# Norm and turn of the latent blocks inside the last feed-forward products, and a router in four column groups

## The chip, the cores and the metric

One core of a Trainium2 chip. The metric is the device time of one execution in microseconds (us), the median of the runs. Engines: PE (TensorE), DVE (VectorE), ACT (ScalarE), POOL (GpSimd), SP (SyncE, which issues most transfers).

## The reference, cut to what matters

Two layers over 256 latent tokens and 256 context tokens of width 1024. Each layer: norm, modulation, token mixing (attention and a gating part that share one input and one output projection), a gated residual of the normed result; then norm, modulation, a feed-forward, and again a gated residual of the normed result. Layer 0's feed-forward is dense and runs on both streams; layer 1's is a mixture of 8 experts, two per token, on the latent stream alone.

```python
f_lat = modulate(rmsnorm(x_lat, pre_ffn_g[l]), ms[3], ms[4])
y_lat = swiglu(f_lat, ...)                       # l = 0; moe_swiglu for l = 1
x_lat = x_lat + ms[5] * rmsnorm(y_lat, post_ffn_g[l])
h_lat = modulate(rmsnorm(x_lat, pre_mix_g[l]), ms[0], ms[1])   # next layer
p_lat = h_lat @ w_in[l]
# moe_swiglu
logits = t @ router_w
top_v, top_i = top_k(logits, 2); top_w = softmax(top_v)
y = sum over e of gates[:, e:e+1] * swiglu(t, w1[e], w3[e], w2[e])
```

## The kernel before

Tokens lie in four blocks of 128 rows: 0 and 1 latent, 2 and 3 context. Each engine has its own hand-written program, and semaphores order the engines; what stands earlier in an engine's program runs earlier on it. Every large product is made of three fp32r products (`mm3`): weights and activations are split into a rounded part (`_hi`) and the rest (`_lo`). Weights come in units of 128 x 1024 through a ring of 8 raw buffers (12 in the expert stage) that SP fills in plan order; ACT writes `w_hi` and DVE subtracts to `w_lo`, in a ring of four (`SPL`). A unit's slot comes free when PE has counted it in `unit_used`; the raw buffer comes free when `lo_done` counts the unit. `split_upto(s)` on ACT or DVE means: bring this engine's part of all units up to s up to date. On DVE it also takes the units of adaLN weights that follow in the plan (`acc`).

The dense feed-forward ends with the second half (`n2 = 1`) of the down projection of the last group: per block of tokens, three units, 18 products into bank 4 + b. DVE adds each block's sum into `y0` (`ffn_add`, L1824), ACT squares it (`ffn_square`, L1307), DVE multiplies latent blocks by the gate (`ffn_gates`, L1794) and POOL the context blocks (L594). Then mean, root and update of `xs` (`post_mean_pair`, `post_root_pair`, `update`, L1804, L1313, L1810, L1865), two blocks at a time, and layer 1's norm: `pre_square`, `pre_mean`, `pre_root`, `pre_scale` (L1242, L1754, L1246, L1759 and L1760), which writes `xn`. PE turns `xn` (`turn_block`, L710) into PSUM banks that `pair_at` names: 4 to 7 for the latent pair, 6, 7, 2, 3 for the context pair. ACT modulates each of the eight 128-column pieces (`modulate_pair`, L1264), DVE splits it (`split_pair`, L1783 and L1784), and `project_after_ffn` begins layer 1's input projection, first column block 0 (latent only, units f to f+3), then column block 1 (all four blocks, f+4 to f+7). `norm_after_ffn` on ACT and on DVE holds the order of all of this by hand.

The router comes after layer 1's mixing. PE turns the two normed blocks (`turn_h`, L698, with warming products L689 ahead of each), ACT modulates the eight pieces (`modulate_h`, L1299), and eight matmuls (16 instructions, L1062) make the logits of 8 experts for 256 tokens. DVE copies them, PE turns them to tokens by experts (L1068), and `route` on DVE finds the two best, their mask (L2068), ranks and rows. PE then gathers the first expert's rows (L1088), and the experts follow: 672 units, six products each.

Of the kernel before, what the change touches and what calls it, by code (L numbers as in the profile page):

```python
# [25 lines left out]
P = 128  # L26
# [179 lines left out]
def program(nc, x, ctx, ada_w, ada_b, post_mix_g, post_ffn_g, w_in, w_out,  # L206
# [6 lines left out]
    with ExitStack() as stack:  # L213
# [80 lines left out]
        rw = place("rw", [P, KD, NE], F32, H + 28672)  # L294
# [229 lines left out]
        def _(pool):  # L524
# [77 lines left out]
            pool.dma_start(rw[:, :, :], router_w[0].rearrange("(k p) e -> p k e", p=P)).then_inc(sg("ws in"), 16)  # L602
# [22 lines left out]
        def _(pe):  # L625
# [65 lines left out]
            def turn_h(key, nb, ks=range(KD)):  # L691

                for b in range(nb):
                    if key == "ffn1":
                        keep_warm(12 if b else 6, ps[:, 7, P * b:P * b + P])
                    pe.wait_ge(sg("xn " + key), b + 1)
                    for k in ks:
                        m = pe.transpose(ps[:, hT_bank(key, k), P * b:P * b + P], xn[:, b, P * k:P * k + P], ident)  # L698
                        if b == nb - 1:
                            m.then_inc(sg("hT ps " + key), 1)  # L700

            def turn_block(key, b):
# [4 lines left out]
                for k in range(KD):  # L707
                    if key == "mix1" and b == 0 and k == 4:
                        pe.wait_ge(sg("y sum"), 2 * NB * len(groups))
                    m = pe.transpose(pair_at(key, b // 2, k)[:, P * (b % 2):P * (b % 2) + P], xn[:, b, P * k:P * k + P], ident)  # L710
                    if b % 2:
                        m.then_inc(sg("hT ps " + key), 1)

            def project_after_ffn():
# [13 lines left out]
                turn_block("mix1", 0)  # L728
                turn_block("mix1", 1)
# [263 lines left out]
            def ffn():  # L993
                for g, (c0, gc) in enumerate(groups):
# [18 lines left out]
                    for n2 in range(2):  # L1013
# [43 lines left out]
            def route():  # L1057

                pe.wait_ge(sg("ws in"), 16 * 3)
                for k in range(KD):  # L1060
                    pe.wait_ge(sg("hT32 ffn1"), k + 1)
                    m = pe.matmul(ps[0:NE, 0, 0:NLAT * P], rw[:, k, :], hT32_late[:, k, 0:NLAT * P], start=(k == 0), stop=(k == KD - 1))  # L1062
                m.then_inc(sg("logits"), 1)
                for tb in range(NLAT):
                    if tb:
                        pe.wait_ge(sg("logits"), 2)
                        for half in range(NLAT):
                            m = pe.transpose(ps[:, half, 0:NE], by_expert[0:NE, half, :], ident[0:NE, 0:NE])  # L1068
# [137 lines left out]
        def _(act):  # L1206
# [84 lines left out]
            def modulate_h(key, l, which, nb):  # L1291

                for k in range(KD):
# [15 lines left out]

            def post_root_pair(p):  # L1310

                act.wait_ge(sg("ms pf0"), p + 1)
# [7 lines left out]
            def norm_after_ffn():  # L1320

                first = first_units["mix1"]
                ffn_square(1, 0)
                ffn_square(1, 1)
                post_root_pair(0)
                pre_square("mix1", 1, 0, 0)
# [4 lines left out]
                split_upto(first + 1)  # L1331
                modulate_pair("mix1", 1, 0, 0, range(2))
                ffn_square(1, 3)
                modulate_pair("mix1", 1, 0, 0, (2, 3))
                post_root_pair(1)
# [3 lines left out]
                modulate_pair("mix1", 1, 0, 0, (6, 7))  # L1339
                pre_square("mix1", 1, 0, 2)  # L1340
                split_upto(first + 4)
# [3 lines left out]
                split_upto(first + 5)  # L1345
                modulate_pair("mix1", 1, 0, 1, range(4))
                split_upto(first + 6)
# [233 lines left out]
            modulate_h("ffn1", 1, 1, NLAT)  # L1581
# [29 lines left out]
        def _(dve):  # L1611
# [144 lines left out]
            def pre_scale(key, b):  # L1756
# [3 lines left out]
                dve.tensor_scalar(xn[:, b, :], xs[:, b, :], st[:, 12 + b:13 + b], None, ALU.mult).then_inc(sg("xn " + key), 1)  # L1760
# [45 lines left out]

            def post_root_pair(p):

                dve.wait_ge(sg("rt pf0"), p + 1)
# [16 lines left out]
            def norm_after_ffn():  # L1826
# [3 lines left out]
                post_root_pair(0)  # L1830
                last = len(groups) - 1
                update(0)
                update(1)
                pre_mean("mix1", 0)
                ffn_add(last, 1, 2)
                pre_scale("mix1", 0)
                pre_mean("mix1", 1)
                split_upto(first + 1)
                pre_scale("mix1", 1)
                ffn_add(last, 1, 3)  # L1840
                part_columns(FFN_SUM[12 * last + 2 * groups[last][1]], 1)
                split_pair("mix1", 0, (0, 1))
                post_mean_pair(1)
                split_pair("mix1", 0, (2, 3))
# [3 lines left out]
                split_pair("mix1", 0, (6, 7))  # L1848
                post_root_pair(1)
                update(2)  # L1850
                update(3)
                split_upto(first + 4)
                pre_mean("mix1", 2)
                pre_scale("mix1", 2)
                pre_mean("mix1", 3)
                pre_scale("mix1", 3)
                split_upto(first + 5)
                split_pair("mix1", 1, range(4))
                split_upto(first + 6)
# [151 lines left out]
            def ffn():  # L2011
                for g, (c0, gc) in enumerate(groups):
# [16 lines left out]
                    for n2 in range(2):  # L2029
# [6 lines left out]
                        for b in range(NLAT if ends and n2 else NB):  # L2036
                            ffn_add(g, n2, b)
                            if ends and n2:
                                ffn_gates(1, (b,))
                        if ends and n2:  # L2040
                            post_mean_pair(0)
                        elif ends:
                            ffn_gates(0, (0, 1))

            def route():
# [9 lines left out]
                dve.tensor_copy(by_expert[0:NE, :, :], ps[0:NE, 0, 0:NLAT * P].rearrange("e (t n) -> e t n", t=NLAT)).then_inc(sg("logits"), 1)  # L2055
                dve.wait_ge(sg("logits"), 3)
                link(dve.tensor_copy(lg.rearrange("p (t e) -> p t e", e=NE), ps[:, 0:NLAT, 0:NE]))
# [5 lines left out]
                for tb in range(NLAT):  # L2063
                    for j in range(2):
                        link(dve.tensor_scalar(oh[:, j, tb, :], iota[:, 0:8], idf[:, 8 * tb + j:8 * tb + j + 1], None, ALU.is_equal))
                    dve.tensor_tensor(rs[:, 80 + tb:81 + tb], mx[:, 8 * tb + 1:8 * tb + 2], mx[:, 8 * tb:8 * tb + 1], ALU.subtract)\
                        .then_inc(sg("gap"), 1)
                dve.tensor_tensor(mask_r[:, :], rs[:, 48:64], rs[:, 64:80], ALU.add).then_inc(sg("mask"), 1)  # L2068
                dve.wait_ge(sg("ranks"), 1)
# [139 lines left out]
            for i in range(2):  # L2209
                split_lo(NS0 + i, expert_raw(i), NS0 + i + 1)  # L2210
# [81 lines left out]
```

## Time and profile before

| | |
|---|---|
| median of 3 runs | 1770.16 us (1768.92 to 1771.59) |
| profiled execution, own time | 1770.16 us |
| its span, first to last instruction | 1768.4 us |
| PE busy in the span | 1710.3 us (97%) |
| DVE, ACT, POOL busy | 1407.9, 1105.9, 79.0 us |
| mean granted clock of TensorE | 0.994 |
| experts and what follows them | from 805 us on |

An L number is a line of the kernel. Matmuls overlap in the pipeline, so a busy PE is not PE at its peak. A row of the instructions in order of time gives start, duration, engine, line, operation, output<-inputs, shape, count, and in brackets the engine's idle time just before it with what ended it. Several instructions of one kind in a row are merged into one row.

### The profile page before, as it was taken

The page shows a single profiled execution, that of the slowest core. Times are in us where ns is not written, and L with a number is a line of the kernel's source. Part 1 is how long each engine was busy: PE and PEld are TensorE (multiplying, and loading weights), DVE is VectorE, ACT ScalarE, POOL GpSimd, SP SyncE. Part 2 cuts the span into 40 slices and gives each one's busy share as a digit, 9 for nine tenths or more (in the row PEclk, how much of TensorE's full clock was granted, in tenths as well). Part 3 has the DMA queues.
Part 4 walks back from the last instruction along what each step waited for, and adds up shares of the span by engine and source line. Part 5 has one row for each costly group of instructions (what it writes and reads, how often), then busy time and mean ns, then how long its engine had stood idle before and what let it go on. Part 6 is the DMA issues. An engine that isn't in the chain of part 4 may idle for free.

```text
span 1768.4 us, 24362 instructions
## 1 busy us (share of the span) xinstructions
PE 1710.3 (97%) x8054; PEld 1385.4 (78%) x8054; DVE 1407.9 (80%) x1654; ACT 1105.9 (63%) x1414; POOL 79.0 (4%) x95
## 2 busy tenths in 40 slices
PE   7998899999999989999999999999999999999997
PEld 4866778888788867677888888888888888888885
DVE  4847667475664578758999999999999999999998
ACT  4436553222222353656888888888888888888886
POOL 0113000000010000401000000000000000000001
PEclk9999999999999999999999999999999999999999
DMA  9848636354574438248999999999999999999995
GB/s 347 282 141 311 221 104 200 110 173 138 165 224 135 141 90 297 85 168 296 388 370 383 389 363 395 380 373 392 370 383 389 362 395 382 371 393 373 379 381 192
DMA packets 229457, 505.28 MB, mean 286 GB/s; under 512 B 16320, under 2 KB 47168, under 8 KB 229104
## 3 DMA queue, kind: packets, MB, share of 16 engines
q1 hardware_dynamic: 225152, 492.78, 78.0%
q0 software_dynamic: 4224, 11.47, 2.2%
q8 instruction: 45, 0.74, 0.2%
q14 instruction: 36, 0.29, 0.1%
HBM read 497.34 MB, written 19.96 MB: 293 GB/s over the span
## 4 chain that ended last, share of the span: by engine, by line
PE 90%; DVE 5%; ACT 2%; issue 1%; DMA 1%; SPq 1%; DVEq 0%; ACTq 0%
PE ps L627 28%; PE ps L629 27%; PE ps L628 27%; PE ps L1146 1%; DMA raw<-in_ada_w 1%; PE ps L927 1%; DVE w_lo L1625 1%; PE ps L891 1%; PE ps L915 0%; PE ps L654 0%; ACT w_hi L1224 0%; PE ps L674 0%; DVE hT_lo L1784 0%; PE ps L1115 0%; ACT pr L1430 0%
## 5 line engine op out<-in xcount | busy, mean ns | idle before, releaser
L1625 DVE TENSOR_TENSOR w_lo<-raw,w_hi 128x1024 fp32r<-128x1024 f32 x570 | 685.2, 1225 | 177.3 <-ACT w_hi L1224 150.2
L1528 ACT ACTIVATE w_hi<-raw 128x1024 fp32r<-128x1024 f32 x448 | 473.0, 1061 | 100.2 <-PE ps L629 100.2
L627 PE MATMUL ps<-w_hi,he_hi 128*128 128x512 f32 x896 | 353.6, 395 | 0.8 <-DVE w_lo L1625 0.8
L629 PE MATMUL ps<-w_hi,he_lo 128*128 128x512 f32 x896 | 349.5, 390 | 0.0
L628 PE MATMUL ps<-w_lo,he_hi 128*128 128x512 f32 x896 | 348.9, 389 | 0.0
L1625 DVE TENSOR_TENSOR w_lo<-raw_more,w_hi 128x1024 fp32r<-128x1024 f32 x224 | 273.5, 1225 | 30.9 <-ACT w_hi L1528 12.3
L1528 ACT ACTIVATE w_hi<-raw_more 128x1024 fp32r<-128x1024 f32 x224 | 237.8, 1063 | 50.7 <-PE ps L629 50.7
L1224 ACT ACTIVATE w_hi<-raw 128x1024 fp32r<-128x1024 f32 x122 | 128.3, 1061 | 202.1 <-PE ps L629 185.7
L629 PEld LDWEIGHTS ps<-w_hi,he_lo 128*128 128x128 f32 x896 | 168.2, 188 | 35.8
L627 PEld LDWEIGHTS ps<-w_hi,he_hi 128*128 128x128 f32 x896 | 168.3, 188 | 34.5 <-DVE w_lo L1625 1.2
L628 PEld LDWEIGHTS ps<-w_lo,he_hi 128*128 128x128 f32 x896 | 168.4, 188 | 33.7
L627 PE MATMUL ps<-w_hi,ae_hi 128*128 128x512 f32 x448 | 175.8, 392 | 0.0
L629 PE MATMUL ps<-w_hi,ae_lo 128*128 128x512 f32 x448 | 174.5, 389 | 0.0
L628 PE MATMUL ps<-w_lo,ae_hi 128*128 128x512 f32 x448 | 174.3, 389 | 0.0
L627 PE MATMUL ps<-w_hi,hT_hi 128*128 128x512 f32 x368 | 149.0, 405 | 9.2 <-ACT proj L1439 3.6
L629 PE MATMUL ps<-w_hi,hT_lo 128*128 128x512 f32 x368 | 144.5, 393 | 0.0
L628 PE MATMUL ps<-w_lo,hT_hi 128*128 128x512 f32 x368 | 144.3, 392 | 0.0
L627 PE MATMUL ps<-hT_hi,w_hi 128*128 128x512 f32 x352 | 137.5, 391 | 1.0 <-DVE hT_lo L1784 1.0
L629 PE MATMUL ps<-hT_hi,w_lo 128*128 128x512 f32 x352 | 137.0, 389 | 0.0
L628 PE MATMUL ps<-hT_lo,w_hi 128*128 128x512 f32 x352 | 137.0, 389 | 0.0
L1642 DVE SCALAR_TENSOR_TENSOR acc<-raw,cstat,acc 128x1024 f32<-128x1024 f32 x84 | 105.2, 1279 | 1.7
L627 PEld LDWEIGHTS ps<-w_hi,hT_hi 128*128 128x128 f32 x368 | 69.5, 189 | 42.1 <-issue 17.8
(269 smaller groups left out, 2004.7 us busy)
## 6 DMA issues: line engine op xcount, KB each, us to landing
raw<-in_moe_w SPq DMA_DIRECT2D x448, 512.0 KB, 6.2
raw_more<-in_moe_w SPq DMA_DIRECT2D x224, 512.0 KB, 6.0
raw<-in_ada_w SPq DMA_DIRECT2D x96, 512.0 KB, 4.5
raw<-in_ffn_w SPq DMA_DIRECT2D x66, 512.0 KB, 4.4
raw<-in_w_in SPq DMA_DIRECT2D x40, 512.0 KB, 6.1
raw<-in_w_out SPq DMA_DIRECT2D x16, 512.0 KB, 6.0
yrows<-in_x SPq DMA_DIRECT2D x9, 512.0 KB, 16.4
xe<-xrows SPq DMA_DIRECT2D x7, 512.0 KB, 6.4
```

The costliest lines, as they stand in the source:

```text
L627: pe.matmul(o, lh, rh, start=start, stop=False)
L628: pe.matmul(o, lh, rl, start=False, stop=False)
L629: return pe.matmul(o, ll, rh, start=False, stop=stop)
L891: m = pe.matmul(scores(l, t)[:, m_, :], qT[l][HD * m_:HD * m_ + HD, h, P * b:P * b + P], kT[HD * m_:HD * m_ + HD, h, k0:512], start=True, ...
L927: m = pe.matmul(ps[:, BANK_O, 0:P], wT[:, i % 2, P * kb:P * kb + P], proj[:, kb0 + kb, 2 * DA + P * h:2 * DA + P * h + P], start=(kb == 0) ...
L1146: m = pe.transpose(ps[:, 4 + s % 2, P * j:P * j + P], ae32[:, s % 2, P * j:P * j + P], ident)
L1224: act.activation(w_hi[:, u.s % SPL, :], raw_at(u.k), ACT.Copy).then_inc(hi_done, 1)
L1528: act.activation(w_hi[:, s % SPL, :], expert_raw(i), ACT.Copy).then_inc(hi_done, 1)
L1625: dve.tensor_tensor(w_lo[:, s_ % SPL, :], src, w_hi[:, s_ % SPL, :].bitcast(F32), ALU.subtract)\
L1642: ins = dve.scalar_tensor_tensor(out=total, in0=raw_at(u.k), scalar=cstat[:, k, r:r + 1], in1=total, op0=ALU.mult, op1=ALU.add)
```

## The change

Hand-over from the feed-forward to layer 1. Block 0 and block 1 are each added, squared, gated, averaged, updated and normed by themselves (`post_mean(b)`, `post_root(b)`); the context pair still goes together. PE turns block 0 ahead of the last block's 18 products and block 1 ahead of the last six of them. The latent pair's turned pieces go into banks 4, 5, 2, 3 and the context pair's into 6, 7, 2, 3. ACT's modulation of the third and later pieces waits until the last product has run. Column block 1 runs its latent half for all four units first, with the turns of blocks 2 and 3 after the second and the third unit, and then its context half. ACT and DVE split unit f+7 inside `norm_after_ffn`.

Router. DVE modulates the odd pieces, between its subtractions of the first and the second expert unit; ACT the even ones. `rw` is widened to 32 columns (POOL clears it first, at another place in SBUF), and the eight matmuls go to four column groups of 32, piece k to group k mod 4. The turned logits are 128 wide and DVE sums the four groups with one reduction. DVE writes `xn` of block 1 in two halves, with a wait on PE for each. The four comparisons for the choices become one, and the two score gaps one subtraction behind the mask.

```diff
@@ pair_at
-                bank = (6, 7, 2, 3)[k // 2] if p else 4 + k // 2
+                bank = ((4, 5, 2, 3), (6, 7, 2, 3))[p][k // 2]
@@ gpsimd
-            pool.dma_start(rw[:, :, :], router_w[0].rearrange("(k p) e -> p k e", p=P)).then_inc(sg("ws in"), 16)
+            link(pool.memset(rw[:, :, :], 0.0))
+            pool.dma_start(rw[:, :, 0:NE], router_w[0].rearrange("(k p) e -> p k e", p=P)).then_inc(sg("ws in"), 16)
@@ tensor: project_after_ffn
-                turn_block("mix1", 0)
-                turn_block("mix1", 1)
...
-                for i in range(2):
-                    pe.wait_ge(lo_done, us[i].s + 1)
-                    part(1, us[i], i, (0, 1))
-                    if i == 0:
-                        turn_block("mix1", 2)
-                        turn_block("mix1", 3)
                 for i, u in enumerate(us):
-                    if i >= 2:
-                        pe.wait_ge(lo_done, u.s + 1)
-                    part(1, u, i, (2, 3) if i < 2 else range(NB)).then_inc(unit_used, 1)
+                    pe.wait_ge(lo_done, u.s + 1)
+                    part(1, u, i, (0, 1))
+                    if i in (1, 2):
+                        turn_block("mix1", i + 1)
+                for i, u in enumerate(us):
+                    part(1, u, i, (2, 3)).then_inc(unit_used, 1)
@@ tensor: ffn
                             for b in range(NB):
+                                if b == NB - 1:
+                                    turn_block("mix1", 0)
                                 for i, u in enumerate(us):
...
+                                    if b == NB - 1 and i == len(us) - 1:
+                                        turn_block("mix1", 1)
                                     m = product(i, b)
@@ tensor: route
-                    pe.wait_ge(sg("hT32 ffn1"), k + 1)
-                    m = pe.matmul(ps[0:NE, 0, 0:NLAT * P], rw[:, k, :], hT32_late[:, k, 0:NLAT * P], start=(k == 0), stop=(k == KD - 1))
+                    pe.wait_ge(sg("hT32 odd ffn1" if k % 2 else "hT32 ffn1"), k // 2 + 1)
+                    q = k % 4
+                    m = pe.matmul(ps[32 * q:32 * q + 32, 0, 0:NLAT * P], rw[:, k, :], hT32_late[:, k, 0:NLAT * P], start=(k < 4), stop=(k >= 4),
+                                  tile_position=(0, 32 * q))
@@ scalar: norm_after_ffn (after)
                 ffn_square(1, 0)
+                post_root(0)
+                pre_square("mix1", 1, 0, 0)
                 ffn_square(1, 1)
                 pre_root("mix1", 0)
+                post_root(1)
                 pre_square("mix1", 1, 0, 1)
                 pre_root("mix1", 1)
+                split_upto(first + 1)
                 ffn_square(1, 2)
                 modulate_pair("mix1", 1, 0, 0, range(2))
+                act.wait_ge(unit_used, first)
                 modulate_pair("mix1", 1, 0, 0, (2, 3))
...
@@ vector: norm_after_ffn (after)
+                ffn_add(last, 1, 0)
+                ffn_gates(1, (0,))
+                post_mean(0)
+                post_root(0)
                 update(0)
+                part_columns(FFN_SUM[12 * last + 2 * groups[last][1]], 1)
+                ffn_add(last, 1, 1)
+                pre_mean("mix1", 0)
+                pre_scale("mix1", 0)
+                ffn_gates(1, (1,))
+                post_mean(1)
+                post_root(1)
                 update(1)
                 ffn_add(last, 1, 2)
                 pre_mean("mix1", 1)
+                pre_scale("mix1", 1)
                 split_upto(first + 1)
+                split_pair("mix1", 0, range(4))
                 split_upto(first + 2)
                 split_pair("mix1", 0, (4, 5))
+                ffn_add(last, 1, 3)
                 split_upto(first + 3)
                 split_pair("mix1", 0, (6, 7))
+                post_mean_pair(1)
+                split_upto(first + 4)
                 post_root_pair(1)
                 update(2)
+                split_upto(first + 5)
                 update(3)
...
@@ vector: route and ahead of it
-                    for j in range(2):
-                        link(dve.tensor_scalar(oh[:, j, tb, :], iota[:, 0:8], idf[:, 8 * tb + j:8 * tb + j + 1], None, ALU.is_equal))
...
+                link(dve.tensor_tensor(oh, iota[:, 0:NE].unsqueeze(1).unsqueeze(1).to_broadcast([P, 2, NLAT, NE]), best, ALU.is_equal))
...
-            for i in range(2):
-                split_lo(NS0 + i, expert_raw(i), NS0 + i + 1)
+            split_lo(NS0, expert_raw(0), NS0 + 1)
+            for k in range(1, KD, 2):
+                dve.wait_ge(sg("hT ps ffn1"), k + 1)
+                dve.tensor_scalar(hT32_late[:, k, 0:NLAT * P], ps[:, hT_bank("ffn1", k), 0:NLAT * P], mod_a[:, 1, 1, k, 0:1],
+                                  mod_b[:, 1, 1, k, 0:1], ALU.mult, ALU.add).then_inc(sg("hT32 odd ffn1"), 1)
+            split_lo(NS0 + 1, expert_raw(1), NS0 + 2)
             route()
```

## Rows read from the trace of the kernel before

**Rows 1.** Stages: from:to, length, busy us of each engine, clock, DMA share, GB/s.
```profile
632.00:660.00 28.00, 21.54 (x108) 17.23 (x106) 22.95 (x49) 16.20 (x31) 3.39 (x3) 1.00 0.35 104
660.00:700.00 40.00, 40.00 (x189) 33.16 (x187) 38.62 (x49) 14.21 (x21) 0.00 (x0) 1.00 0.80 275
...
920.00:1040.00 120.00, 120.00 (x549) 99.40 (x548) 111.59 (x102) 98.21 (x104) 0.00 (x0) 1.00 1.02 381
```

**Rows 2.** Waits from 805 us on: who, for whom, us in total, times, longest.
```profile
ACT w_hi L1528 <- PE ps L629: 150.9, 523, 0.5
```

**Rows 3.** PE in order of time: start us, us, instruction, idle before.
```profile
615.19 0.47 PE L627 MATMUL ps<-w_hi,at_hi 128*128 128x512 f32 x1
...
631.63 0.60 PE L710 MATMUL ps<-cst,xn 128*128 128x128 f32 x4
635.77 1.53 PE L710 MATMUL ps<-cst,xn 128*128 128x128 f32 x12 [3.55 <-DVE y L1824]
638.26 0.47 PE L627 MATMUL ps<-w_hi,hT_hi 128*128 128x512 f32 x1 [0.96 <-DVE hT_lo L1784]
...
651.31 0.50 PE L627 MATMUL ps<-w_hi,hT_hi 128*128 128x512 f32 x1 [1.85 <-DVE w_lo L1625]
```

**Rows 4.** DVE in order of time, end of the feed-forward.
```profile
620.21 0.67 DVE L1824 TENSOR_TENSOR y<-y,ps 128x512 f32<-128x512 f32 x1
...
625.21 0.69 DVE L1794 TENSOR_TENSOR y<-y,gg 128x512 f32<-128x512 f32 x1 [0.86 <-ACT sgf L1307]
625.82 0.15 DVE L1804 TENSOR_TENSOR st<-st 128x2 f32<-128x2 f32 x1
...
626.64 2.61 DVE L1865 SCALAR_TENSOR_TENSOR xs<-y,st,xs 128x1024 f32<-128x1024 f32 x2
...
637.36 0.29 DVE L1783 CAST hT_hi<-hT 128x256 fp32r<-128x256 f32 x1 [1.09 <-ACT hT L1264]
637.69 0.43 DVE L1784 TENSOR_TENSOR hT_lo<-hT,hT_hi 128x256 fp32r<-128x256 f32 x1
...
638.70 1.25 DVE L1804 TENSOR_TENSOR st<-st 128x2 f32<-128x2 f32 x1
```

**Rows 5.** ACT in order of time, the same stretch.
```profile
636.77 1.02 ACT L1264 ACTIVATE hT<-ps,mod_b,mod_a 128x256 f32<-128x256 f32 x2 [3.99 <-PE ps L710]
```

**Rows 6.** POOL in order of time, the same stretch.
```profile
638.47 1.46 POOL L594 TENSOR_TENSOR y<-y,gg 128x512 f32<-128x512 f32 x1 [5.30 <-ACT sgf L1307]
```

**Rows 7.** DVE in order of time, layer 1's projection.
```profile
665.79 1.22 DVE L1625 TENSOR_TENSOR w_lo<-raw,w_hi 128x1024 fp32r<-128x1024 f32 x1
...
703.20 1.23 DVE L1625 TENSOR_TENSOR w_lo<-raw,w_hi 128x1024 fp32r<-128x1024 f32 x1 [2.82 <-ACT w_hi L1224]
```

**Rows 8.** PE in order of time, router.
```profile
789.94 3.70 PE L1062 MATMUL ps<-hT,rw 128*8 128x256 f32 x16
...
797.73 0.27 PE L1076 MATMUL ps<-mask_r,ones_r 128*128 128x8 f32 x1 [1.76 <-DVE mask_r L2068]
...
799.39 6.35 PE L1088 MATMUL ps<-perm,hrow 128*128 128x128 f32 x32 [0.56 <-DVE perm L2073]
```

**Rows 9.** DVE in order of time, router and the mixing ahead of it.
```profile
778.46 1.28 DVE L1865 SCALAR_TENSOR_TENSOR xs<-zmix,st,xs 128x1024 f32<-128x1024 f32 x1
...
781.65 0.75 DVE L1760 TENSOR_SCALAR xn<-xs,st 128x1024 f32<-128x1024 f32 x1
...
794.92 0.17 DVE L2057 COPY rs<-ps 128x16 f32<-128x16 f32 x1 [0.76 <-PE ps L1068]
...
796.29 0.50 DVE L2065 TENSOR_SCALAR rs<-cst,rs 128x8 f32<-128x8 f32 x2
```

**Rows 10.** ACT in order of time, router.
```profile
789.23 3.76 ACT L1299 ACTIVATE hT<-ps,mod_b,mod_a 128x256 f32<-128x256 f32 x8 [0.48 <-PE ps L698]
```

**Rows 11.** PE in order of time, first adaLN sums, in four column groups.
```profile
40.03 1.07 PE L647 MATMUL ps<-raw,cstat 128*32 128x256 f32 x16
```

**Rows 12.** PE by stages of 2 us: busy, clock, DMA share, GB/s.
```profile
798.00:800.00 2.00, 1.44 (x7) 0.50 0.00 0
```

More of the change, by code:

```diff
@@ L1067, in route @@
                         for half in range(NLAT):
-                            m = pe.transpose(ps[:, half, 0:NE], by_expert[0:NE, half, :], ident[0:NE, 0:NE])
+                            m = pe.transpose(ps[:, half, 0:P], by_expert[:, half, :], ident)
                         m.then_inc(sg("logits"), 1)
@@ L1289, in modulate_first, with modulate_h @@
                         split_upto(first + k // 2 + 1)
-            def modulate_h(key, l, which, nb):
-                for k in range(KD):
+            def modulate_h(key, l, which, nb, ks):
+                for k in ks:
                     if k == 0:
@@ L1339, in norm_after_ffn @@
                 modulate_pair("mix1", 1, 0, 0, (6, 7))
+                ffn_square(1, 3)
+                split_upto(first + 4)
+                post_root_pair(1)
+                split_upto(first + 5)
                 pre_square("mix1", 1, 0, 2)
-                split_upto(first + 4)
+                split_upto(first + 6)
                 pre_root("mix1", 2)
@@ L1580, in _ @@
                 split_expert_unit(i, 0, 0)
-            modulate_h("ffn1", 1, 1, NLAT)
+            modulate_h("ffn1", 1, 1, NLAT, range(0, KD, 2))
             for i in range(2, AHEAD + 1):
@@ L1759, in pre_scale @@
                 link(dve.reciprocal(st[:, 12 + b:13 + b], st[:, 8 + b:9 + b]))
-                dve.tensor_scalar(xn[:, b, :], xs[:, b, :], st[:, 12 + b:13 + b], None, ALU.mult).then_inc(sg("xn " + key), 1)
+                for o in ((slice(0, 512), slice(512, D)) if key == "ffn1" and b else (slice(0, D),)):
+                    dve.tensor_scalar(xn[:, b, o], xs[:, b, o], st[:, 12 + b:13 + b], None, ALU.mult).then_inc(sg("xn " + key), 1)
             def prenorm(key, nb, update):
@@ L1805, in post_mean_pair, with post_mean, post_root @@
                 dve.tensor_scalar(st[:, o], st[:, o], 1.0 / D, EPS, ALU.mult, ALU.add).then_inc(sg("ms pf0"), 1)
+            def post_mean(b):
+                o, q = slice(20 + b, 21 + b), slice(16 + b, 17 + b)
+                dve.wait_ge(sg("ss pf0"), NB + b + 1)
+                link(dve.tensor_tensor(st[:, o], st[:, q], st[:, o], ALU.add))
+                dve.tensor_scalar(st[:, o], st[:, o], 1.0 / D, EPS, ALU.mult, ALU.add).then_inc(sg("ms pf0"), 1)
+            def post_root(b):
+                dve.wait_ge(sg("rt pf0"), b + 1)
+                link(dve.reciprocal(st[:, 28 + b:29 + b], st[:, 24 + b:25 + b]))
+                dve.wait_ge(sg("z pf0"), 3 + b)
             def post_root_pair(p):
-                dve.wait_ge(sg("rt pf0"), p + 1)
+                dve.wait_ge(sg("rt pf0"), p + 2)
                 link(dve.reciprocal(st[:, 28 + 2 * p:30 + 2 * p], st[:, 24 + 2 * p:26 + 2 * p]))
@@ L2035, in ffn @@
                         ends = g == len(groups) - 1
-                        for b in range(NLAT if ends and n2 else NB):
+                        if ends and n2:
+                            continue
+                        for b in range(NB):
                             ffn_add(g, n2, b)
[L2038 to L2042, printed above, removed]
+                        if ends:
                             ffn_gates(0, (0, 1))
@@ L2054, in route @@
                 dve.wait_ge(sg("logits"), 1)
-                dve.tensor_copy(by_expert[0:NE, :, :], ps[0:NE, 0, 0:NLAT * P].rearrange("e (t n) -> e t n", t=NLAT)).then_inc(sg("logits"), 1)
+                dve.tensor_copy(by_expert[:, :, :], ps[:, 0, 0:NLAT * P].rearrange("p (t n) -> p t n", t=NLAT)).then_inc(sg("logits"), 1)
                 dve.wait_ge(sg("logits"), 3)
-                link(dve.tensor_copy(lg.rearrange("p (t e) -> p t e", e=NE), ps[:, 0:NLAT, 0:NE]))
+                by_quarter = ps[:, 0:NLAT, 0:P].rearrange("p t (q e) -> p t e q", q=4)[:, :, 0:NE, :]
+                link(dve.tensor_reduce(lg.rearrange("p (t e) -> p t e", e=NE), by_quarter, AX.X, ALU.add))
                 for tb in range(NLAT):
```

42 lines of the change are left out of this document (15 added, 27 removed).

## The prediction

> **What bounds the kernel now.** I read the table of stages first, then the waits of the expert stage, then the instructions in order of time around the two places that the diff touches. In the expert stage PE is busy all of the time and the clock is full [rows 1]; the ACT instructions that prepare weights wait 523 times there for PE and never for a transfer [rows 2]. So PE paces everything behind 805 us, and whatever starts it earlier moves the end by as much. The diff touches no expert work. It touches two places ahead of it where PE stands still.
>
> The first is the hand-over from the feed-forward to layer 1: between 632 and 660 us PE works 21.5 of 28 us [rows 1]. The last 72 products run from 615.19 to 631.6 us, 0.228 us apart, and then PE waits three times: 3.55 us inside the transposes of block 0 (for an addition into y whose PSUM bank the next transpose needs), 0.96 us until the first products, and 1.85 us for the weights of unit f+4 (f is layer 1's first projection unit) [rows 3]. Together 6.4 us. The first two gaps are a chain of DVE and ACT steps that begins when a block's y is complete; the third is DVE, which did the context blocks' update before that unit's subtraction.
>
> The second is the router: ACT makes eight modulated columns, 0.47 us apart, and PE's 16 logit matmuls take 3.70 us behind it [rows 8, 10]; later PE waits 1.76 us for DVE's expert mask [rows 8].
>
> **The hand-over, step by step.** Per block the chain is: addition to gate product 1.53 us (0.67 and the wait of 0.86 for ACT's square), gate product to update 1.43 us [rows 4]; update to xn 3.19 us and xn itself 0.75 us, both taken from the same steps after layer 1's mixing, where no other work lies between [rows 9]. The change does not move the first link: DVE is held by a subtraction until 620.21 us [rows 4].
> - Block 0: 620.21 + 1.53 + 1.43 + 3.19 = 626.4 us. The new order puts block 1's addition and its square on ACT before block 0's root; I add 0.55, up to 0.86 (that same wait). xn is done at 627.2 to 628.0, I take 627.7. PE has finished blocks 0 to 2 (54 of the 72 products) at 615.2 + 54 x 0.228 = 627.5. So PE waits 0 to 0.5 us before the eight transposes (0.11 us each, from 1.53 for 12 [rows 3]).
> - Block 1: its gate product follows block 0's xn: 627.6 + 1.43 + 3.19 + 0.75 = 633.0. PE is through the transposes and 12 products at 627.7 + 0.9 + 2.74 = 631.3, so it waits about 1.7 us with the last six products behind the transposes. They end at 633.0 + 0.9 + 1.4 = 635.3.
> - First products: modulation to product took 1.49 us [rows 3, 5]. ACT first prepares f+1 and squares block 2, so it modulates at about 633.5, during the last product; products could start at 635.0, that is at once at 635.3. But POOL's gate product of a context block (1.46 us) falls here now. Before, a DVE addition of two columns that began inside one lasted 1.25 us instead of 0.15, to within 0.02 us of POOL's end [rows 4, 6]. Held like that, the first product comes at 636.1.
>
> By rows alone I put the start at 635.7, against 638.26: 2.6 us won, bounds 2.2 and 2.9. The Trainium skill, "SBUF — State Buffer", "SBUF: two separate sides", says that DVE and GpSimd take the shared port pair as an exclusive lock for a whole instruction. The 1.25 us of [rows 4] agrees. By that rule the cast and the subtraction of the first column both wait behind POOL, which gives the start at 636.1 us, and by it the sum would be 1763.8 us.
>
> - The gap for f+4: from 635.7 the four first units (48 products) end at 646.6. Between 633.0 and then DVE has four weight subtractions at 1.23 [rows 7], eight cast-and-subtract pairs at 0.29 + 0.43 [rows 4], the last addition 0.67 and small steps: about 11.8 us of 13.6, at worst 14.7 with two holds by POOL. The context blocks' updates now come after it. The 1.85 us go, at worst 0.8 of them stays.
>
> Sum here: 2.6 + 1.85 = 4.5 us, bounds 3.2 and 5.2. No product or transpose is added or removed, so PE's work stays. **What is late next:** units f+4 to f+7 stay in the four-slot ring until their context half, so f+8 has to wait for f+4's: 646.6 + four latent halves and two turns (48 x 0.228 + 2 x 0.9) + one context half (12 x 0.228) = 662.1, and about 1.2 for ACT's part, as long as DVE's. It is split at 663.3 instead of 665.79 us. From there DVE works without a pause to 700.3 and then waits 2.82 us for ACT [rows 1, 7]. It gets 2.5 us earlier by itself and has 2.8 of slack, so up to 5.3 us of an earlier PE pass are not held up; 4.5 aren't. Attention then moves as a whole.
>
> **The router.** DVE now makes the odd four columns, ACT the even four.
> - ACT ends at 789.23 + 4 x 0.47 = 791.1 instead of 793.0 [rows 10]. A DVE step on 256 PSUM columns isn't in the trace; for 512 the addition to y takes 0.67, for two columns an addition takes 0.15 [rows 4]: those are the ends; I take 0.40 (one PSUM source, half the columns). Four end at about 791.0 (789.9 to 792.0).
> - Four column groups: 16 matmuls of the same 256 columns in such groups took 1.07 us [rows 11] against 3.70 in one. Logits end at about 792.0 instead of 793.6. Without overlap they would end at 793.5, with nothing won.
> - DVE now does the second weight subtraction and the constants behind its columns: 791.0 + 1.2 + 0.5 = 792.6. It, not PE, sets the next step. Logits to the step on the turned logits took 1.28 us [rows 8, 9], so it comes at 793.5 to 793.9 instead of 794.92: 1.3 us, bounds 0 and 1.5. The transposes are 128 wide instead of 8, the copy becomes a small reduction: 0.05.
> - The four comparisons and two subtractions ahead of the mask (796.29 to 797.50, the mask 0.23 ahead of PE's start [rows 8, 9]) become one comparison of 32 columns, about 0.2. 1.0 us won, 0.9 to 1.1.
>
> Sum 2.3, bounds 0.9 and 2.6. At nothing I put: the halves of xn(1), one more DVE start, hidden behind the warming matmuls that PE does in that time; POOL's clearing of the router weights, which delays their load by less than POOL's 1.46 us [rows 6], while block 1's chain of 3.19 + 0.75 us and its transposes lie between the load and its use. Uncovered, each would cost what it lasts: 0.1 and at most 1.5.
>
> **Total.** 4.5 + 2.3 = 6.8 us off the profiled execution's 1770.16, which is also the median of the runs: 1763.4 us. About 0.2% (3.5 us) is what a measurement can tell here.
>
> **Rivals.**
> 1. The clock stays up in the router. PE's clock is at half from 798 us on [rows 12], after 4.1 us in which PE had only transposes and a 1.76 us wait; the 32 gather matmuls then take 6.35 us [rows 8]. The stretch shrinks to 3.4 us (792.0 to 795.4). For: in the hand-over PE stood longer and the clock stayed full [rows 1]. Against: nothing in the trace says which length decides. At full clock the gather would take about half, some 2.7 us less: 1760.7.
> 2. DVE becomes the bound of the hand-over: xn(1) or f+8 late by 2 us. For: DVE is busy 38.6 of 40 us from 660 to 700 [rows 1], the chain has a dozen changes of engine, POOL can hold DVE twice. The hand-over then yields 2.5: 1765.4.
> 3. The change doesn't pay, since transfers pace the experts: DMA engines are occupied throughout there [rows 1]. Then time saved ahead is waited for later: 1770. Against: [rows 2].
> 4. Slower: block 0's transposes now stand ahead of block 3's 18 products in PE's queue. If xn(0) is late by d, all of PE is late by d. Beyond d = 6.8 the whole gain is gone, beyond 10.3 the kernel is measurably slower; d = 11 gives 1774.4. The chain above would have to last 17 us instead of 7; only holds by POOL stretch it, and POOL's product for block 2 starts after xn(1).
>
> **Chances.** The sum as worked, 1761.8 to 1764.9: 0.50; rival 1: 0.20; rival 2, 1764.9 to 1766.6: 0.16; rival 3, or half the gain eaten elsewhere: 0.11; rival 4: 0.03. The range of 1759.6 to 1766.8 leaves out rivals 3 and 4 and reaches to the ends of 1 and 2. Faster 0.86, same 0.11, slower 0.03.
>
> **What would show it.** Hand-over: the waits between 627 and 660 us add up to some 2 us, one of about 1.7 ahead of block 1's transposes, none for f+4; layer 1's scores start 4.5 us earlier. Router: logits within 2.5 us, the mask 2.3 us earlier relative to the transposes ahead of it. Expert stage: the same length. It is wrong if a wait of several us stands ahead of block 0's transposes, if DVE's pause ahead of f+15 (the 2.82 us) is gone and the scores wait for it, or if the clock in the router differs.

## The result, and the profile after

The changed kernel takes 1759.09 us (median of 6 runs, 1756.79 to 1760.88), the kernel before 1768.76 us in the same comparison (6 runs, 1765.28 to 1771.59): ratio 0.9944, 95% interval 0.9934 to 0.9955. That is 9.7 us where 6.8 were forecast, and 0.5 us below the end of the range. The profiled execution has a span of 1756.4 us and an own time of 1758.24 us; TensorE's mean granted clock is 0.998 in it, against 0.994.

Stages of the changed kernel, columns as in [rows 1]:

```profile
632.00:660.00 28.00, 27.30 (x130) 22.20 (x129) 26.33 (x51) 17.80 (x33) 3.92 (x3) 1.00 0.57 178
660.00:700.00 40.00, 38.63 (x187) 31.35 (x189) 36.83 (x42) 16.95 (x24) 0.00 (x0) 1.00 0.74 253
920.00:1040.00 120.00, 120.00 (x548) 99.39 (x548) 111.04 (x102) 98.29 (x103) 0.00 (x0) 1.00 1.03 380
```

In the hand-over PE (TensorE) now works 27.3 of 28 us; before it was 21.5. The expert stage is what it was. From 660 to 700 us PE shows idle time only because attention has moved into that stretch.

PE in order of time, end of the feed-forward (the last 72 products start at 613.77 us, 1.42 us earlier than in [rows 3], ahead of any code that changed):

```profile
626.20 1.09 PE L710 MATMUL ps<-cst,xn 128*128 128x128 f32 x8
...
631.41 1.10 PE L710 MATMUL ps<-cst,xn 128*128 128x128 f32 x8 [1.36 <-DVE xn L1771]
634.48 0.47 PE L628 MATMUL ps<-w_hi,hT_hi 128*128 128x512 f32 x1 [0.58 <-DVE hT_lo L1795]
```

Two waits are left of the three in [rows 3], 1.94 us in place of 6.4. Block 0's transposes start with no wait, and none stands ahead of unit f+4. DVE and POOL in that stretch:

```profile
632.57 1.30 DVE L1794 CAST hT_hi<-hT 128x256 fp32r<-128x256 f32 x1
...
634.25 0.29 DVE L1794 CAST hT_hi<-hT 128x256 fp32r<-128x256 f32 x1
...
662.64 1.23 DVE L1635 TENSOR_TENSOR w_lo<-raw,w_hi 128x1024 fp32r<-128x1024 f32 x1 [1.60 <-ACT w_hi L1226]
```

```profile
632.01 1.71 POOL L594 TENSOR_TENSOR y<-y,gg 128x512 f32<-128x512 f32 x1 [14.22 <-ACT sgf L1309]
```

The first cast lasts 1.30 us and ends 0.15 us after POOL's gate product; the next one lasts 0.29.

The router, PE first, then DVE and ACT:

```profile
781.48 1.90 PE L1063 MATMUL ps<-hT,rw 128*32 128x256 f32 x16
...
787.06 0.27 PE L1078 MATMUL ps<-mask_r,ones_r 128*128 128x8 f32 x1 [0.99 <-DVE mask_r L2095]
...
788.54 5.44 PE L1090 MATMUL ps<-perm,hrow 128*128 128x128 f32 x32 [0.76 <-DVE perm L2101]
```

```profile
780.80 1.90 DVE L2240 TENSOR_SCALAR hT<-ps,mod_a,mod_b 128x256 f32<-128x256 f32 x4 [0.15 <-PE ps L700]
...
785.17 0.22 DVE L2087 TENSOR_REDUCE rs<-ps 128x16 f32<-128x64 f32 x1 [0.53 <-PE ps L1070]
...
786.60 0.19 DVE L2094 TENSOR_TENSOR rs<-cst,rs 128x32 f32<-128x32 f32 x1
```

```profile
780.77 1.93 ACT L1301 ACTIVATE hT<-ps,mod_b,mod_a 128x256 f32<-128x256 f32 x4 [0.48 <-PE ps L700]
```

Against [rows 8], the logits take 1.90 us for 3.70, the mask's wait is 0.99 for 1.76, and the gather takes 5.44 for 6.35.

Cut into stretches between instructions that both kernels have, the two profiled spans differ by 12.0 us, 2.3 more than the medians do:

| stretch on PE | before | after | won |
|---|---|---|---|
| start to the first of the last 72 products | 615.19 | 613.77 | 1.42 |
| to layer 1's first product | 23.07 | 20.71 | 2.36 |
| to its first scores | 63.14 | 60.96 | 2.18 |
| to the router's first warming product | 82.44 | 79.94 | 2.50 |
| to the first logit product | 6.10 | 6.10 | 0 |
| to the mask's product | 7.79 | 5.58 | 2.21 |
| to the gather (its first matmul) | 1.66 | 1.48 | 0.18 |
| to the first expert product | 6.11 | 5.19 | 0.92 |
| from there to the end | 962.9 | 962.7 | 0.2 |

The lines with changed code win 4.54 and 2.21 us: the forecast was 4.5 and 2.3. The rest, 1.42 + 2.50 + 0.18 + 0.92 us, lies where both kernels run the same instructions. There the granted clock differs. Before (first fence) and after (second), columns as in [rows 1], the clock is the third number from the end; 0.50 is half clock, and a value between 0.50 and 1.00 is a stretch that is partly at half:

```profile
110.00:115.00 5.00, 3.58 (x9) 2.87 (x10) 2.63 (x6) 2.38 (x9) 2.22 (x5) 0.68 0.02 2
740.00:750.00 10.00, 6.60 (x41) 5.72 (x40) 7.50 (x21) 7.77 (x17) 4.61 (x8) 0.83 0.16 53
750.00:760.00 10.00, 7.46 (x42) 6.79 (x43) 5.08 (x16) 4.76 (x13) 0.00 (x0) 0.82 0.01 2
790.00:800.00 10.00, 7.68 (x43) 4.53 (x43) 4.79 (x28) 6.82 (x11) 0.00 (x0) 0.89 0.34 105
800.00:810.00 10.00, 10.00 (x51) 9.23 (x51) 5.50 (x15) 4.76 (x7) 4.43 (x4) 0.76 0.71 261
```

```profile
110.00:115.00 5.00, 3.49 (x18) 2.61 (x22) 2.73 (x6) 2.69 (x10) 2.12 (x5) 1.00 0.02 2
740.00:750.00 10.00, 6.09 (x48) 5.43 (x48) 5.42 (x16) 5.56 (x16) 0.05 (x1) 1.00 0.17 52
750.00:760.00 10.00, 9.62 (x45) 7.76 (x46) 9.02 (x18) 6.21 (x11) 0.00 (x0) 1.00 0.65 231
790.00:800.00 10.00, 9.46 (x46) 8.14 (x45) 6.41 (x17) 6.52 (x9) 4.45 (x4) 0.84 0.82 291
```

One and the same mixing product of layer 1's attention, before and then after, shows both of the clock's levels (1.2 and 2.4 GHz); the wait ahead of it is the same:

```profile
750.10 2.05 PE L874 MATMUL ps<-proj,wsT 128*128 128x128 f32 x8 [1.57 <-DVE proj L1916]
```

```profile
743.27 1.13 PE L870 MATMUL ps<-proj,wsT 128*128 128x128 f32 x8 [1.57 <-DVE proj L1947]
```

The wait ahead of layer 0's products, too, is the same in both, and what follows it is not. Before (first two rows) and after:

```profile
111.42 0.50 PE L627 MATMUL ps<-w_hi,hT_hi 128*128 128x512 f32 x1 [1.66 <-ACT proj L1439]
...
112.54 0.63 PE L627 MATMUL ps<-w_hi,hT_hi 128*128 128x512 f32 x1
```

```profile
111.51 0.50 PE L628 MATMUL ps<-w_hi,hT_hi 128*128 128x512 f32 x1 [1.66 <-ACT proj L1449]
...
112.32 0.39 PE L628 MATMUL ps<-w_hi,hT_hi 128*128 128x512 f32 x1
```

So the theory to test is: the change's own work won what was forecast, and the other 2.9 us are stretches at half clock that the kernel before has in most executions and the changed one in few (Theory 1). The rival is that the change wins them itself (Theory 2).

### The profile page after: what moved, and what is told of

Same layout as the page of the kernel before. It is cut to its first block, busy times and chain, and to the rows that moved or that the text cites. A ratio compares the mean times of both kernels' runs of the same rounds, so it can differ in the third digit from the quotient of the medians.

```text
span 1756.4 us, 24367 instructions
## 1 busy us (share of the span) xinstructions
PE 1703.8 (97%) x8054; PEld 1381.1 (79%) x8054; DVE 1410.5 (80%) x1658; ACT 1104.6 (63%) x1411; POOL 80.0 (5%) x96
## 4 chain that ended last, share of the span: by engine, by line
PE 90%; DVE 5%; ACT 2%; issue 1%; DMA 1%; SPq 0%; DVEq 0%; ACTq 0%
PE ps L628 28%; PE ps L630 28%; PE ps L629 28%; PE ps L1148 1%; DVE w_lo L1635 1%; PE ps L887 1%; PE ps L923 1%; DMA raw<-in_ada_w 1%; PE ps L911 0%; PE ps L655 0%; PE ps L675 0%; PE ps L749 0%; PE ps L1117 0%; ACT pr L1440 0%; ACT w_hi L1226 0%
```

## The experiments

All ratios are to the kernel before, run on the same chip in the same comparison.

**The two kernels again, and each half of the change alone.** The diff falls apart into the hand-over (order of work on PE, ACT and DVE, banks, norms by block) and the router (column groups, shared modulates, one comparison).

> The kernel before, unchanged, as the yardstick. Theory 1 (the part of the gain that the sum does not hold, 2.9 us, is the clock: stretches at half clock fall in or out by chance from one execution to the next): its median lies within 2 us of 1768.8, its single executions spread over 4 to 7 us, and in its profile the half-clock stretches (about 110 us, about 748 us, about 800 us) are not all the ones of the first profile. Theory 2 (the change itself keeps the clock up): the spread is below 2 us and the same three stretches are there.

> The hand-over of the change alone, with the router of before. Theory 1: 4.5 us faster than before (ratio 0.9975), since from the last 72 products to layer 1's first scores it gains 4.5 us and nothing behind that changes but by chance. Theory 2: 7 us (0.996), as the attention behind it keeps its clock because it begins earlier.

> The router of the change alone, with the hand-over of before. Theory 1: 2.4 us faster than before (ratio 0.9987): logits to mask 2.2 us shorter, the gather about as before. Theory 2: 4 to 5 us (0.9975), as the shorter wait ahead of the gather lets it run at full clock for longer.

> The changed kernel again, on the chip of the other three. Theory 1: the gain is the sum of the two parts, 6.9 us within 1.5 us (0.9961), and its profile has half-clock stretches that the first one has not. Theory 2: 9.7 us (0.9945), with no half-clock stretch in layer 1's attention.

| kernel | median us | ratio, interval | profile: clock under 0.97 in the 10 us from |
|---|---|---|---|
| before again | 1770.26 | 1.0005 [0.9995, 1.0016] | 20, 110, 740, 750, 790, 800 |
| hand-over alone | 1763.04 | 0.9970 [0.9959, 0.9982] | 740, 790 |
| router alone | 1767.14 | 0.9989 [0.9980, 0.9998] | 630, 740, 750, 790 |
| changed again | 1758.13 | 0.9947 [0.9933, 0.9961] | none |

These four don't decide between the theories. The router alone came out as Theory 1 has it: 0.9975, Theory 2's number, lies outside its interval. The interval of the hand-over alone holds both numbers. The changed kernel again came out at Theory 2's 0.9947 with no half clock in layer 1's attention; Theory 1's 0.9961 lies outside. And the kernel before showed its three stretches once more, where Theory 1 had expected others, but its runs spread over 7.3 us, where Theory 2 had expected less than 2.

The stretches of the table above repeat to 0.1 us wherever the clock is the same: the hand-over alone wins 2.36 + 2.17 us, the router alone 2.21. The 0.18 us ahead of the gather is clock as well: the hand-over alone, with the old router, takes 1.49 us there. As times the halves give 6.5 and 2.4 us under this comparison's 1769.52, more for the hand-over than its 4.5; its runs also have a mean clock of 0.9953, those of the router alone and of the kernel before 0.9930. The time follows that clock: of the 28 runs of the kernel before, 10 at 0.991 have a median of 1770.8 us, 9 at 0.993 1769.2, 4 at 0.995 1766.9 and 4 at 0.996 1765.7. The changed kernel at 0.996 takes 1759.2 us (3 runs of the first comparison; 1760.0 with the one run of this comparison). At an equal clock that is 5.8 to 6.5 us apart. Over all 70 runs of the kernel before whose clock is on record and the 12 of the changed one, a straight line of time against mean clock falls by 0.96 us per 0.001, and the two kernels lie 6.6 us apart on it (95%: 6.0 to 7.3), which is near the forecast for the work. The gather of the changed kernel took 3.81 us this time, at full clock, and its first expert product followed it after 3.57 us instead of 5.19:

```profile
788.50 3.81 PE L1090 MATMUL ps<-perm,hrow 128*128 128x128 f32 x32 [0.76 <-DVE perm L2101]
```

The hand-over alone and the changed kernel have the same instructions on PE up to the router, and yet the one profile shows half clock at 740 us and the other doesn't. What falls at such a place differs between executions of one kernel too: the runs of the kernel before have mean clocks from 0.990 to 0.997. But the kernel counts as well: 0.996 or more is on record for 10 of 70 runs of the kernel before, 5 of 11 of the hand-over alone and 11 of 12 of the changed kernel.

**Products in the waits.** Constant products that nobody reads, put into the waits ahead of the stretches at half clock, in the kernel before and in the changed one:

```diff
+ if l == 0 and f == 2:                      # projection inside layer 0's attention
+     keep_warm(12, ps[:, BANK_W, 0:P])
  pe.wait_ge(sg("proj%d" % l), proj_n[l][2] + c)
...
+ if l and t == n:                           # 14, 12 and 10 in layer 1's tail
+     keep_warm(14, ps[:, 0, 0:P])
...
+ keep_warm(12, ps[:, 3, P:2 * P])           # 7 in the changed kernel
  pe.wait_ge(sg("mask"), 1)
...
+ keep_warm(4, ps[:, 0, 256:256 + P])
  pe.wait_ge(sg("perm"), NLAT)
```

> The kernel before, with products of a constant that nobody reads put into waits of TensorE: 12 ahead of the projection's third step in layer 0 (the 1.66 us before 111.42), 14, 12 and 10 in the tail of layer 1's attention (1.93, 1.57 and 1.36 us), 12 and 4 in the router's waits for the mask and the permutation (1.76 and 0.56 us). Theory 1 (the 2.9 us that the change won beyond the forecast are TensorE's clock, which falls behind such waits in most executions of before and in few of the changed kernel): the rows behind these waits stay at 0.40 us, mean clock 0.997 or more against 0.993, gather 3.5 to 3.9 us against 6.35, time about 1764.5 us (1763.5 to 1766), 3 to 5.5 us under before. Theory 2 (the change itself lifts the clock, or took the 2.9 us elsewhere): clock and time stay within 1 us of before. Rival 3 (the added products only delay the chain): 0.5 to 2 us slower.

> The changed kernel with the same products in the same waits (7 in place of 12 ahead of the mask, since that wait is 0.99 us now). Theory 1: mean clock 0.997 to 0.998, time 1757 to 1758.5, 0 to 2 us under the changed kernel; and the distance to the kernel before with the same products is 6.3 to 7.0 us, the forecast for the code alone. Theory 2: the distance stays at 9.5 to 11 us.

Before with them: 1769.05 us, 0.9992 [0.9983, 1.0001]. Changed with them: 1762.28, 0.9952 [0.9938, 0.9965]. The clock stayed up in all three places in both kernels, and the mean clock of the runs was 0.9955 for the kernel before (0.9925 to 0.9937 without the products) and 0.9974 for the changed one (0.9963 and 0.9975 without), but no time was won and the changed kernel lost 3 to 4 us. I had taken a product for 0.12 us. In the changed kernel's trace 14 of them are 28 matmuls and outlast the wait of 1.93 us by over a microsecond:

```profile
741.78 3.29 PE L690 MATMUL ps<-cst 128*128 128x128 f32 x28
744.91 0.60 PE L915 MATMUL ps<-cst,pr 128*128 128x128 f32 x4
```

In the kernel before the time lost on the chain was about what the clock gave, in the changed one it was more: from the scores to the router's first warming product it takes 82.48 us instead of 79.94. The third rival named there gave the reason, though only the changed kernel got slower by it. It was a fault of the experiment, which was made again with half the products (6; 6, 5, 4; 6 or 3; 2).

> The kernel before with half the constant products of the run before: 6 in layer 0's wait of 1.66 us, 6, 5 and 4 in the tail of layer 1's attention, 6 and 2 in the router. One of them is two matmuls and took 0.235 us in that run's rows (28 matmuls, 3.29 us), not the 0.12 us it was sized by, so that run's products were longer than the waits and the chain paid for them; these are 1.41 us in 1.66, 1.41 in 1.93, 1.18 in 1.57, 0.94 in 1.36, 1.41 in 1.76 and 0.47 in 0.56. Theory 1 (the clock in dips behind these waits): dips gone as there, without the delay: mean clock 0.995 or more, time 1764 to 1766.5 us, 2.5 to 5 us under before. Theory 2 (these dips cost nothing in the time of the whole): 1768 to 1769.5 us.

> The changed kernel with the same halved products (3 ahead of the mask, 2 ahead of the permutation). Theory 1: mean clock 0.997 or more, 1757 to 1758.5 us, and 6.3 to 7.2 us under the kernel before with the same products. Theory 2: the distance to that one is 9 to 11 us.

Before with half of them: 1765.46 us, 0.9979 [0.9970, 0.9988], so 3.5 us under the kernel before (1768.98). Changed: 1758.04, 0.9941 [0.9928, 0.9955], not to be told from the changed kernel without them (0.9944 and 0.9947). The distance between the two is 7.4 us by the medians and 6.7 by the ratios, no longer the 9.7 to 11.4 seen without them. Theory 1 had put it at 6.3 to 7.2 and the changed kernel's mean clock at 0.997 or more, which was 0.9966; Theory 2 had 9 to 11. The intervals of the two ratios leave some 3 us to either side of 6.7, so the times alone would not exclude 9. The stretches do: with no line of the change in it, the filled kernel before takes in the places at issue what the changed kernel takes.

| stretch on PE | before | before, half the products | changed |
|---|---|---|---|
| start to the first of the last 72 products | 615.19 | 613.77 | 613.77 |
| layer 1's first scores to the router's first warming product | 82.44 | 79.96 | 79.94 |
| gather to the first expert product | 6.11 | 3.60 | 5.19 (3.57 in the second profile) |

So the gain beyond the forecast is half clock that the changed kernel doesn't have, and filling the waits gives it to the kernel before too. That the changed kernel comes without most of it in nearly every run, as Theory 2 has it, is also so; by what, no run here shows. The places in the kernel before, filled and at full clock (the gather took 6.35 us in [rows 8]):

```profile
743.16 1.50 PE L689 MATMUL ps<-cst 128*128 128x128 f32 x12
745.16 0.66 PE L919 MATMUL ps<-cst,pr 128*128 128x128 f32 x4 [0.50 <-ACT wT L1422]
...
748.28 1.13 PE L876 MATMUL ps<-proj,wsT 128*128 128x128 f32 x8 [0.45 <-DVE proj L1926]
...
795.70 3.84 PE L1098 MATMUL ps<-perm,hrow 128*128 128x128 f32 x32
```

In that profile the clock fell in the old hand-over instead, where nothing had been filled and PE waits 3.55 us; the change takes that place away:

```profile
630.00:640.00 10.00, 5.54 (x26) 4.28 (x25) 7.25 (x19) 5.15 (x12) 3.48 (x3) 0.79 0.18 54
640.00:650.00 10.00, 10.00 (x40) 8.13 (x39) 8.76 (x16) 4.85 (x9) 0.00 (x0) 0.87 0.44 131
```

It cost 0.48 us there (63.62 instead of 63.14 us from the first product to the scores), where about as much half clock cost 2.5 us between 740 and 760 us. So an equal mean clock is not an equal loss, and the line of time against clock above is rough: by its clock this kernel's time lies 2.3 us below the line of the kernel before.

**GpSimd's gate product later.** In the changed kernel PE's 0.58 us before the first product stands behind the cast of 1.30 us under POOL's product. The first edit moves that product behind two split columns, the second moves block 3's as well:

```diff
  pool.wait_ge(sg("ss pf0"), NB * half + b + 1)
+ if half and b == 2:                        # second kernel: if half:
+     pool.wait_ge(sg("hT mix1"), 2)         #     ..., 2 if b == 2 else KD
  pool.tensor_tensor(y, y, gg[...], ALU.mult)
```

> The changed kernel, with GpSimd's last-but-one gate product (1.71 us at 632.01) held until two columns of the first latent pair are split. If the 1.30 us of VectorE's first cast is its wait for GpSimd: that cast takes 0.29 us, TensorE's 0.58 us before the first product falls to 0.1 or less, the first product comes 0.5 us earlier, a later cast (third to fifth column) takes 1.2 to 1.5 us instead with no wait of TensorE behind it; time 0.4 to 0.6 us less at equal clock. Rival (the cast waits for something else): 1.30 and 0.58 stay, time the same.

> Both edits on the changed kernel: products in the waits and GpSimd's product late. If both reasons hold: 1756.5 to 1758 us, 0.4 to 0.6 us under the changed kernel with the products alone. If neither: the time of the changed kernel.

> The changed kernel with both of GpSimd's last gate products late: block 2's behind the second split column, as in the run before, and block 3's behind the eighth. With block 2's alone the first product came 0.75 us earlier, and the wait came back as 0.74 us ahead of the last columns, behind the cast of 1.39 us under GpSimd's second product. If that second lock is what gave it back: both waits under 0.2 us, the first scores 0.5 to 0.8 us earlier than in the changed kernel, time 0.4 to 0.8 us less at equal clock. Rival: block 3's product now ends last for the gates of the context pair, whose split comes 1 us or more later; the gain is lost there, time the same or up to 0.5 us more.

Block 2's alone: 1758.53 us, 0.9942 [0.9928, 0.9955]; with the oversized products of above: 1762.89, 0.9962 [0.9949, 0.9976]; both blocks' late: 1758.74, 0.9951 [0.9938, 0.9965]. None differs from its base, but an interval of some 2.4 us to either side cannot tell the 0.4 to 0.8 us expected; the stages can. DVE of the first, then POOL and PE:

```profile
632.46 0.29 DVE L1796 CAST hT_hi<-hT 128x256 fp32r<-128x256 f32 x1
...
634.42 1.05 DVE L1796 CAST hT_hi<-hT 128x256 fp32r<-128x256 f32 x1 [0.54 <-ACT hT L1268]
...
640.70 1.39 DVE L1796 CAST hT_hi<-hT 128x256 fp32r<-128x256 f32 x1
```

```profile
634.02 1.30 POOL L596 TENSOR_TENSOR y<-y,gg 128x512 f32<-128x512 f32 x1 [16.34 <-DVE hT_lo L1797]
640.49 1.46 POOL L596 TENSOR_TENSOR y<-y,gg 128x512 f32<-128x512 f32 x1 [5.17 <-ACT sgf L1311]
```

```profile
642.70 0.47 PE L630 MATMUL ps<-w_hi,hT_hi 128*128 128x512 f32 x1 [0.74 <-DVE hT_lo L1797]
```

The first cast is 0.29 us, so it was POOL that held it, and the first product comes 0.76 us earlier in its stretch (19.95 for 20.71 us). But PE then waits 0.74 us for the last columns, behind the cast under POOL's other product, and the scores come 0.2 us later than in the changed kernel. With both late, DVE and PE show the wait further back, and a weight subtraction is held instead of a cast:

```profile
644.53 2.33 DVE L1637 TENSOR_TENSOR w_lo<-raw,w_hi 128x1024 fp32r<-128x1024 f32 x1
```

```profile
660.54 0.50 PE L630 MATMUL ps<-w_hi,hT_hi 128*128 128x512 f32 x1 [0.59 <-DVE hT_lo L1797]
```

From 634 to 660 us DVE has no pause over 0.6 us, and each of POOL's products costs it 0.8 to 1.1 us wherever it is put. The rival's outcome came, the same time, but not by its reason: the context columns' split, which it had 1 us or more later, starts 41.87 us behind the first of the last 72 products, as in the changed kernel. PE only gets there sooner and waits for it. That only less work for VectorE would win the 0.6 us is argued from this and was not run.

**Modulates on ScalarE alone.** The router of the changed kernel with four column groups, but all eight modulates on ACT again.

```diff
- modulate_h("ffn1", 1, 1, NLAT, range(0, KD, 2))
+ modulate_h("ffn1", 1, 1, NLAT, range(KD))
- for k in range(1, KD, 2): ...              # DVE's four modulates
- pe.wait_ge(sg("hT32 odd ffn1" if k % 2 else "hT32 ffn1"), k // 2 + 1)
+ pe.wait_ge(sg("hT32 ffn1"), k + 1)
```

> The changed kernel with all eight modulates of the router on ScalarE (0.48 us each); the four column groups stay. If the logits' products are paced by the modulates: 3.7 to 3.8 us in place of 1.90, mask 1.8 us later, time 1.5 to 2 us over the changed kernel at equal clock. If the groups alone do it: 1.9 to 2.3 us, and no change.

1761.61 us, 0.9962 [0.9948, 0.9975]. The column groups without the sharing give nothing on the logits, which go at ACT's pace again:

```profile
783.03 3.71 PE L1063 MATMUL ps<-hT,rw 128*32 128x256 f32 x16
```

The mask comes 1.30 us later than in the changed kernel, not 1.8, since DVE does its constants while the logits run and the turned logits then wait 0.5 us less. The time is 2.5 us over the changed kernel's 1759.09. All five runs have a clock of 0.996; over the changed kernel's four runs at 0.996 (1760.0) it is 1.6 us, within the 1.5 to 2 expected. The profiled span is 2.9 us longer: 1.30 of it is the mask, and 1.52 lie ahead of the last 72 products, where this execution has the clock down at 20 and 110 us and the changed kernel's has not.

## Why the prediction was wrong

**The step that failed is the total.** It took 6.8 us "off the profiled execution's 1770.16, which is also the median of the runs", as if all that the diff does not touch would take the same time again. The clock outside the router was put at nothing, without a reason. That execution held 5.0 us of half clock (1.42 + 2.50 + 0.18 + 0.92) that the profiled execution of the changed kernel doesn't have; over the medians the difference is 2.9 us. Rival 1 had the mechanism, but for the router alone and at 0.20; its 1760.7 us is still too long. The stretch at 740 to 760 us, the largest, has no term in the sum, since no line of the diff lies there, although the windows of the kernel before show it. The worth of filling the waits is measured: 3.5 us in the kernel before, too little to tell in the changed one.

**Hand-over, 4.5 us with bounds 3.2 and 5.2: right, 4.54.** That it is so close is luck in part: its two terms came out 0.24 under and 0.33 over. First products 2.36 of the forecast 2.6: block 0 without a wait, block 1 with 1.36 us instead of 1.7, and 0.58 us ahead of the first product, of which the forecast had taken 0.4. By the rule of the Trainium skill, "SBUF — State Buffer", "SBUF: two separate sides", it would have come 20.9 us behind the start of the last 72 products, by rows alone 20.5; it came after 20.71, and after 19.95 without POOL's product in the way. So the hold is real, as that page has it, and cost 0.76 us there; the instructions around it were quicker than forecast. The gap for f+4 went in full, 2.18 us with what followed it, against 1.85.

**What is late next: right, but without the room that was forecast.** The subtraction for f+8 comes at 662.64 us, which is 664.1 with the 1.42 us of the earlier start added, against 663.3: 1.73 us earlier than before, not 2.5. With the pause of 2.82 us that makes 4.55 us in place of 5.3, and the gain of 4.54 uses it up: DVE's pause ahead of f+15 is gone.

```profile
697.26 1.23 DVE L1635 TENSOR_TENSOR w_lo<-raw,w_hi 128x1024 fp32r<-128x1024 f32 x1
...
701.13 0.17 DVE L1962 RECIPROCAL att<-att 128x2 f32<-128x2 f32 x1 [1.51 <-ACT pr L1440]
```

Nothing of the gain is held up, for the scores wait 1.37 us for ACT's kT and not for DVE, in both kernels. The next pause of DVE, 1.51 us in attention, is also in both.

**Router, 2.3 us with bounds 0.9 and 2.6: right, 2.21.** The step on the turned logits comes 1.29 us earlier behind the first logit product (forecast 1.3), the mask's product another 0.92 (forecast 1.0). The modulates on DVE take 0.475 us each, not 0.40, and end with ACT's; the logits' 16 products go at their pace, 1.90 us. The merged comparison takes 0.19 us as forecast. POOL clears the router weights in 0.51 us, at 773.68 us, some 7 us ahead of their use, which costs nothing, as put.

**The rivals.** Of the six profiles with the four column groups and no filled waits, two show the gather at full clock, of the three with the old router none: rival 1 is borne out in part. Transfers pace nothing (the expert stage kept its 962.7 us); block 0's norm was not late. DVE is not late in the hand-over, but it is the next bound there, as moving POOL's products showed.

**Left open.** Why a wait of a given length is followed by half clock in one execution and not in the next. The five profiles of kernels with both halves and no filled waits show none at 740 us, the four of the other unfilled kernels all do, although PE's instructions up to there are the same in the hand-over alone. The Trainium skill, "TensorE: Matmul & The Clock Gate", "What's actually happening", says that the window of the clock's monitor runs freely and doesn't start anew with a kernel, so that one kernel varies from run to run. The runs of one kernel between 0.990 and 0.997 agree with it. No run here shows what sets the share, nor why the changed kernel's is so much smaller.

## What to carry to other kernels

Read the granted clock over the whole span before a sum is made against one execution's time, and see how the runs' times go with their clocks: here 0.001 of mean clock was about 1 us of 1770, and what a profile holds at half clock may not be there next time, in either direction. Where half clock follows a wait on TensorE that can't be removed, products that fill part of the wait can pay: here 0.7 to 0.9 of its length won 3.5 us in the kernel before, and twice as many won nothing or lost. Moving an instruction that holds another engine moves the hold; in both tries here it came back as a wait further on.

## What was not expected of the hardware

A cast with one SBUF input is held until GpSimd's product ends, as the two-input steps are: 1.30, 1.05 and 1.39 us against 0.29, each ending 0.14 to 0.15 us behind POOL's end; with POOL's product moved, the 1.30 became 0.29. And waits of 1.66 us (layer 0) and 1.93 us (the tail of layer 1's attention) have half clock behind them in some executions and full clock in others, while 3.55 us in the old hand-over passed at full clock in the kernel before and was followed by half clock in the one with half the products.
